# Weight tiles of half a megabyte in seven slots, with the low half written over the landed tile

### What does this kernel compute?

```python
def trunk_layer(x, cx, c, c_ctx, ...):
    sh1, sc1, ga1, sh2, sc2, ga2 = modulation(c, w_mod, b_mod)        # and the same of c_ctx
    u = (rmsnorm(x, g_mix) * (1 + sc1) + sh1) @ w_in                  # and the same of cx
    p, gq, gk, gv, gg, rf, rb, aq, ak, av = split_in(u)
    mix = jnp.concatenate([pool_mixer(p, w_pool, s_pool),
                           gla_output(o_gl, gg, g_gla, x.dtype),      # gated linear attention, both ways
                           latent_attention(ql, k_all, v_all)], axis=-1) @ w_out
    x = x + ga1 * mix
    x = x + ga2 * squared_relu_mlp(rmsnorm(x, g_mlp) * (1 + sc2) + sh2, w_up, w_down)
...
def _gated_deltanet(h, w_in, conv_w, a_log, dt_bias, norm_w, w_out):
    proj = h @ w_in
    qkv = jax.nn.silu(_causal_depthwise_conv(proj[..., :n_qkv], conv_w))
...
def _swiglu(h, w_in, w_out):
    gu = h @ w_in
    return (jax.nn.silu(gu[..., :FFN_HIDDEN]) * gu[..., FFN_HIDDEN:]) @ w_out
```

### Which lines change?

RAW, three slots of 2048 elements a partition, becomes seven slots of 1024. WLO has no memory of its own any more: it is laid over RAW, so that VectorE writes the low part in place of the landed tile. WHI has seven slots too. A tile has half as many rows (two blocks of 128 in products by rows, four in products by columns). A slot is loaded again when TensorE has used its tile. ScalarE and VectorE split up to four tiles ahead of the one whose work they come to, across modulation tiles as well, and the cap on splits during the mixers is gone. Row products have twice as many steps; LAG goes from 3 to 4 of these, VectorE's and GpSimd's lag in the dilated projection from 1 to 2.

```diff
-NRAW = 3
-NW = 2
-LAG = 3
+NS = 7
+AHEAD = 4
+ROWK = 2
+LAG = 4
...
-        RAW = sb("RAW", NRAW * 2048)
-        whi0 = here()
-        WHI = sb("WHI", NW * 2048, F32R)
-        wlo0 = here()
-        WLO = sb("WLO", NW * 2048, F32R)
+        raw0 = here()
+        RAW = sb("RAW", NS * 1024)
+        WLO = alias("WLO", NS * 1024, F32R, raw0)
+        WHI = sb("WHI", NS * 1024, F32R)
...
         def load_weights():
             for t in tiles:
-                if t.i >= NRAW:
-                    had = tiles[t.i - NRAW]
-                    if had.j is None:
-                        sp.wait_ge(pe_gemm, ("used", had.i))
-                    else:
-                        sp.wait_ge(dve_w, ("lo", had.i, 1))
+                if t.i >= NS:
+                    sp.wait_ge(pe_gemm, ("used", t.i - NS))
...
-        def act_splits(upto):
-
-            while act.j <= min(upto, act.cap, len(split_tiles) - 1):
-                t = split_tiles[act.j]
-                for h, a, b in halves_of(t):
-                    act.wait_ge(w_land[t.i % NRAW], t.i)
-                    if t.j >= NW:
-                        act.wait_ge(pe_gemm, ("used", split_tiles[t.j - NW].i))
-                    act.act(t.hi[:, a:b], t.raw[:, a:b], ACT.Copy).then_inc(act_w, ("hi", t.i, h))
+        def act_ahead(t):
+
+            while act.j < len(tiles) and act.j <= t.i + AHEAD:
+                w = tiles[act.j]
+                if w.split:
+                    act.wait_ge(w_land[w.i % NS], w.i)
+                    n = w.nk * w.n
+                    act.act(w.hi[:, 0:n], w.raw[:, 0:n], ACT.Copy).then_inc(act_w, ("hi", w.i))
                 act.j += 1
...
+        def dve_ahead(t):
+
+            while dve.j < len(tiles) and dve.j <= t.i + AHEAD:
+                w = tiles[dve.j]
+                if w.split:
+                    dve.wait_ge(act_w, ("hi", w.i))
+                    n = w.nk * w.n
+                    dve.tt(w.lo[:, 0:n], w.raw[:, 0:n], w.hi[:, 0:n].bitcast(F32), ALU.subtract).then_inc(dve_w, ("lo", w.i))
                 dve.j += 1
...
         def spec(name, idx, k0, nk, c0, n):
-            return [(name, idx, k, min(4, k0 + nk - k), c0, n) for k in range(k0, k0 + nk, 4)]
+            return [(name, idx, k, min(ROWK, k0 + nk - k), c0, n) for k in range(k0, k0 + nk, ROWK)]
...
         def act_mods(ms):
             for m in ms:
+                act_ahead(tile_of["w_mod", chunks[m][0], 6, 512 * chunks[m][1]])
                 act_modulate(m)
...
+        LASTC = 8 // ROWK - 1
+
+        PSTEPS = [[(n, c, ti) for n in NAMES for c in range(LASTC + 1) for ti in tls_of(n, l)] for l in range(2)]
...
         def pe_cols(key, name, idx, c0, t0, nt, need):
-            t = use(name, idx, 0, 8, c0, 256)
-            hi, lo = t.of(t.hi), t.of(t.lo)
+            ts = [use(name, idx, k, 4, c0, 256) for k in (0, 4)]
...
-                if (r := d_given(s - 1)) and r[0] == "qk":
+                if (r := d_given(s - 2)) and r[0] == "qk":
...
-            weave((inv, 20), (rest, 24))
+            weave((inv, 20), (rest, 23))
...
         def solo(l):
-            return 8 + LAG
+            return 4 * (LASTC + 1) + LAG
...
-        def projections_cap(engine, l):
-
-            engine.cap = tile_of["w_in", l, 4, COLS[NAMES[-1]][0]].j
```

More of the change, by code:

```diff
@@ L54, in __init__ @@
     def __init__(self):
-        self.eng, self.held, self.j, self.cap, self.squared = None, {}, 0, 10 ** 9, None
+        self.eng, self.held, self.j, self.squared = None, {}, 0, None
     def begin(self, eng):
-        self.eng, self.held, self.j, self.cap, self.squared = eng, {}, 0, 10 ** 9, None
+        self.eng, self.held, self.j, self.squared = eng, {}, 0, None
     def wait_ge(self, signal, key):
@@ L144, with __init__ @@
 class Tile:
-    def __init__(self, i, j, name, idx, k0, nk, c0, n):
-        self.i, self.j, self.name, self.idx, self.k0, self.nk, self.c0, self.n = i, j, name, idx, k0, nk, c0, n
+    def __init__(self, i, split, name, idx, k0, nk, c0, n):
+        self.i, self.split, self.name, self.idx, self.k0, self.nk, self.c0, self.n = i, split, name, idx, k0, nk, c0, n
     def of(self, ap):
@@ L275, in program @@
                                     "ld_gf", "ld_row", "ld_di", "ld_lm", "ld_xr", "st_out")]
-        w_land = [signal(f"w_land{i}", 16) for i in range(NRAW)]
+        w_land = [signal(f"w_land{i}", 16) for i in range(NS)]
         act_c, dve_c, pe_c, pool_c = [signal(n) for n in ("act_const", "dve_const", "pe_const", "pool_const")]
@@ L315, in wait_free @@
             raise KeyError(had)
-        tiles, split_tiles, tile_of = [], [], {}
+        tiles, tile_of = [], {}
         def use(name, idx, k0, nk, c0, n, split=True):
@@ L323, in use @@
             if key not in tile_of:
-                t = Tile(len(tiles), len(split_tiles) if split else None, *key[:3], nk, c0, n)
+                t = Tile(len(tiles), split, *key[:3], nk, c0, n)
                 tiles.append(t)
[L326 to L331, removed]
+                s = t.i % NS
+                t.raw, t.hi, t.lo = [x[:, 1024 * s:1024 * s + 1024] for x in (RAW, WHI, WLO)]
                 tile_of[key] = t
@@ L336, in load_weights @@
             for t in tiles:
-                if t.i >= NRAW:
-                    had = tiles[t.i - NRAW]
-                    if had.j is None:
-                        sp.wait_ge(pe_gemm, ("used", had.i))
-                    else:
-                        sp.wait_ge(dve_w, ("lo", had.i, 1))
+                if t.i >= NS:
+                    sp.wait_ge(pe_gemm, ("used", t.i - NS))
                 src = T[t.name] if t.name == "pm" else T[t.name][t.idx]
                 src = src[128 * t.k0:128 * (t.k0 + t.nk), t.c0:t.c0 + t.n].rearrange("(k p) n -> p k n", p=128)
-                sp.dma(t.of(t.raw), src).then_inc(w_land[t.i % NRAW], t.i)
@@ L347, in halves_of @@
-        def halves_of(t):
-            n = t.nk * t.n
-            return ((0, 0, n // 2), (1, n // 2, n))
-        def act_splits(upto):
-            while act.j <= min(upto, act.cap, len(split_tiles) - 1):
-                t = split_tiles[act.j]
-                for h, a, b in halves_of(t):
-                    act.wait_ge(w_land[t.i % NRAW], t.i)
-                    if t.j >= NW:
-                        act.wait_ge(pe_gemm, ("used", split_tiles[t.j - NW].i))
-                    act.act(t.hi[:, a:b], t.raw[:, a:b], ACT.Copy).then_inc(act_w, ("hi", t.i, h))
-                act.j += 1
@@ L362, in dve_splits @@
[L362 to L368, removed]
+                sp.dma(t.of(t.raw), src).then_inc(w_land[t.i % NS], t.i)
+        def act_ahead(t):
[5 more added lines that the diff above has]
+                    act.act(w.hi[:, 0:n], w.raw[:, 0:n], ACT.Copy).then_inc(act_w, ("hi", w.i))
+                act.j += 1
@@ L375, in pe_rows, with tile @@
+        def tile(w):
+            return tile_of[w[0], w[1], w[2], w[4]]
         def pe_rows(key, ws, tls, lhs, need):
@@ L386, in pe_rows @@
                         kk = t.k0 - ws[0][2] + k
-                        pe.wait_ge(dve_w, ("lo", t.i, 2 * k // t.nk))
+                        pe.wait_ge(dve_w, ("lo", t.i))
                         need(kk, ti)
@@ L401, in act_rows @@
                     if ti == tls[0]:
-                        act_splits(tile_of[w[0], w[1], w[2], w[4]].j + 1)
+                        act_ahead(tile(w))
                     if c == len(ws) - 1 and evac:
@@ L410, in dve_rows @@
                     if ti == tls[0]:
-                        dve_splits(tile_of[w[0], w[1], w[2], w[4]].j + 1)
+                        dve_ahead(tile(w))
                     if c == len(ws) - 1 and evac:
@@ L437, in pe_modulate @@
             for k0 in (0, 4):
-                t = use("w_mod", l, k0, 4, 512 * ch, 512, False)
-                v = t.of(t.raw)
-                pe.wait_ge(w_land[t.i % NRAW], t.i)
+                ts = [use("w_mod", l, k0 + k, 2, 512 * ch, 512, False) for k in (0, 2)]
+                for t in ts:
+                    pe.wait_ge(w_land[t.i % NS], t.i)
                 for k in range(4):
-                    i = pe.matmul(b[32 * k:32 * k + 32, :], SC2[:, k0 + k, :], v[:, k, :], k0 == 0, k0 == 4)
-                i.then_inc(pe_gemm, ("used", t.i), ("mod", m))
+                    i = pe.matmul(b[32 * k:32 * k + 32, :], SC2[:, k0 + k, :], ts[k // 2].of(ts[k // 2].raw)[:, k % 2, :], k0 == 0, k0 == 4)
+                i.then_inc(pe_gemm, ("used", ts[0].i), ("used", ts[1].i), ("mod", m))
         def act_modulate(m):
@@ L498, in dve_mods @@
             for m in ms:
+                dve_ahead(tile_of["w_mod", chunks[m][0], 6, 512 * chunks[m][1]])
                 yield
@@ L679, in act_start @@
                 act_turned("in0", ti, True)
-            act_splits(1)
+            act_ahead(tile_of["w_in", 0, 0, COLS[NAMES[0]][0]])
         def dve_start():
@@ L706, in dve_start @@
             dve.copy(MU[:, :], AR[:, 2048:3072]).then_inc(dve_c, "mu")
-            dve_splits(1)
+            dve_ahead(tile_of["w_in", 0, 0, COLS[NAMES[0]][0]])
```

(82 more changed lines are left out.)

### What does the profiler show before the change?

One profiled execution on the slowest core, in us unless ns is written; L12 is line 12 of the kernel. 1 busy time (PEld: TensorE's weight loads), 2 busy tenths in 40 slices (PEclk: granted clock), 3 DMA queues, 4 the chain that ended last, 5 costly groups with the idle time before them and its releaser, 6 DMA issues.

```text
span 2177.3 us, 27114 instructions
## 1 busy us (share of the span) xinstructions
PE 1948.7 (90%) x11407; PEld 1646.1 (76%) x11407; DVE 1025.7 (47%) x1519; ACT 810.9 (37%) x1298; POOL 301.8 (14%) x359
## 2 busy tenths in 40 slices
PE   5888789979999998868989977988899999988999
PEld 2676456768888887644788967977789977868997
DVE  2236552253333335255455545764355545575553
ACT  3422232243223234423344534433244434434443
POOL 1003100121212221020111210021200004300000
PEclk8898686789999999978899988999899999999999
DMA  7223332312332322253445543420055554503554
GB/s 267 78 97 141 111 117 78 135 58 78 97 97 97 97 80 87 66 196 107 144 135 194 174 146 97 136 78 20 23 167 175 182 186 157 197 23 116 183 185 135
DMA packets 182069, 268.83 MB, mean 123 GB/s; under 512 B 7606, under 2 KB 102522, under 8 KB 181692
## 3 DMA queue, kind: packets, MB, share of 16 engines
q1 hardware_dynamic: 176740, 257.32, 35.9%
q0 software_dynamic: 1744, 6.03, 0.8%
q10 hardware_dynamic: 3464, 3.75, 0.5%
HBM read 266.03 MB, written 1.05 MB: 123 GB/s over the span
## 4 chain that ended last, share of the span: by engine, by line
PE 77%; DVE 10%; ACT 5%; POOL 2%; DMA 2%; issue 2%; SPq 0%; POOLq 0%; DVEq 0%; ACTq 0%
PE ps L69 74%; PE ps L77 3%; DVE WLO L86 2%; DVE AR L96 2%; DVE AR L86 2%; DMA RAW<-in_w_mod_dram 1%; ACT WHI L80 1%; POOL SM L86 1%; ACT AR L80 1%; POOL XR L86 1%; DVE SM L99 1%; DMA RAW<-in_w_in_dram 1%; DVE TL L86 1%; ACT TH L80 1%; ACT XR L80 1%
## 5 line engine op out<-in xcount | busy, mean ns | idle before, releaser
L86 DVE TENSOR_TENSOR WLO<-RAW,WHI 128x1024 fp32r<-128x1024 f32 (+2 forms) x402 | 470.1, 1211 | 339.1 <-ACT WHI L80 339.0
L80 ACT ACTIVATE WHI<-RAW 128x1024 fp32r<-128x1024 f32 (+2 forms) x402 | 390.0, 1020 | 336.8 <-PE ps L69 319.6
L69 PE MATMUL ps<-TH,WHI 128*128 128x256 f32 (+1 forms) x1408 | 433.7, 308 | 21.1 <-DVE WLO L86 14.1
L69 PE MATMUL ps<-TL,WHI 128*128 128x256 f32 (+1 forms) x1408 | 431.8, 307 | 0.0
L69 PE MATMUL ps<-TH,WLO 128*128 128x256 f32 (+1 forms) x1408 | 431.4, 306 | 0.0
L69 PEld LDWEIGHTS ps<-TH,WHI 128*128 128x128 f32 x1408 | 275.5, 196 | 33.5 <-issue 19.6
L69 PEld LDWEIGHTS ps<-TL,WHI 128*128 128x128 f32 x1408 | 275.4, 196 | 10.1
L69 PEld LDWEIGHTS ps<-TH,WLO 128*128 128x128 f32 x1408 | 275.2, 195 | 10.2
L80 ACT ACTIVATE AR<-ps 128x512 f32<-128x512 f32 (+3 forms) x255 | 120.0, 488 | 420.0 <-PE ps L69 348.0
L69 PE MATMUL ps<-WHI,TH 128*128 128x512 f32 (+3 forms) x624 | 245.5, 393 | 11.7 <-DVE WLO L86 11.2
L69 PE MATMUL ps<-WLO,TH 128*128 128x512 f32 (+3 forms) x624 | 236.8, 379 | 0.0
(11 more groups left out here) (169 smaller groups left out, 2300.6 us busy)
## 6 DMA issues: line engine op xcount, KB each, us to landing
RAW<-in_w_mod_dram SPq DMA_DIRECT2D x48, 1024.0 KB, 6.7
RAW<-in_ffn_w_in_dram SPq DMA_DIRECT2D x44, 1024.0 KB, 5.1
RAW<-in_w_up_dram SPq DMA_DIRECT2D x32, 1024.0 KB, 5.4
RAW<-in_w_down_dram SPq DMA_DIRECT2D x32, 1024.0 KB, 5.1
RAW<-in_ffn_w_out_dram SPq DMA_DIRECT2D x20, 1024.0 KB, 5.0
RAW<-in_dil_w_in_dram SPq DMA_DIRECT2D x18, 1024.0 KB, 5.0
RAW<-in_gdn_w_in_dram SPq DMA_DIRECT2D x16, 1024.0 KB, 5.7
RAW<-in_w_in_dram SPq DMA_DIRECT2D x12, 1024.0 KB, 6.0
```

What stands on the lines that cost most here:

```text
L69: return Made(None if self.eng is None else self.eng.matmul(o, l, r, start=start, stop=stop))
L80: return Made(None if self.eng is None else self.eng.activation(o, i, f, **k))
L86: return Made(None if self.eng is None else self.eng.tensor_tensor(o, a, b, op))
```

### What were the times without the change?

| | before |
|---|---|
| median of 3 runs | 2185.14 us (2180.76 to 2185.57) |
| the profiled execution | 2179.32 us |
| span of the profile | 2177.3 us, granted clock 0.911 |
| PE busy | 1948.7 us (90%) |
| VectorE, ScalarE, GpSimd busy | 1025.7, 810.9, 301.8 us |
| HBM read | 266.03 MB, 123 GB/s over the span |
| PE busy from 599 to 653 us (first MLP) | 54.00 of 54.00 us, clock 1.00 |
| PE busy from 218 to 272 us (first mixers) | 39.87 of 54.00 us, clock 0.64 |
| PE busy from 1306 to 1361 us (delta network) | 43.30 of 55.00 us, clock 0.81 |

### What did the forecast say?

The prediction took TensorE, busy 90% of the span, to bound the kernel. It counted 21 us won less 16 lost, so 5 us, with perhaps 3 or 4 more from finer transfers: 2176 us, range 2140 to 2210.

### What happened to the run time?

The edit cost 0.86% of the run time.

The change makes the kernel slower. The median of 9 runs is 2196.37 us (2185.88 to 2204.19), beside 2180.76 us (2164.53 to 2185.57) for the kernel before on the same chips; the ratio is 1.0086, with a 95% interval of 1.0049 to 1.0123. Ratios here are taken over the single runs in the faster of two states and not of the two medians, which would give 1.0072. The profiled span grew from 2177.3 to 2194.2 us, by 16.9 us.

The account below looks back on a forecast made before the run.

Parts of the forecast that it names:

- the sum: Whole kernel: 21 us won less 16 us lost, so 5 us go from the profiled state.
- projections leave their features less time: Projections: features and banks get less time in microseconds; no size was given.
- the danger in the two layers' mixers: Mixers: ScalarE stands before an absent landing, TensorE stalls behind features; 20 us per layer, 2215 us; slower 0.35.
- 6 matmuls were 2.3 us: Last weight tile of a product: a token tile ends after 6 matmuls of 390 ns, not 12 in 4.7 us.
- Waits for the split: TensorE's waits for WLO, whole span: half of 25.3 us, about 13, goes with splits two megabytes ahead.
- six boundaries: Stage boundaries: split work ahead of residual and normalization is done earlier, some 2.7 us at each, 16 us.
- 8 taken back: Convolution stretch: splits stay the same VectorE work in the same order, taking back perhaps 8 of 29 us.
- finer transfers: Start of the kernel: finer transfers may give 3 or 4 us more.
- Unchanged stretches: Long MLP and SwiGLU stretches: nothing to remove; convolution stretch: period stays about 8 us.
- Closings: Less norm chain hidden: about 5 us at two closings with four token tiles, 1 us at six with two; 16 us.

### Why was the prediction wrong?

The prediction said 2176 us, 0.4% under the 2185.14 us then known for the kernel before, and held slower for possible at 0.35; 2196.37 us was measured, inside its range of 2140 to 2210 but on the other side of the kernel before (2180.76 us on the same chips).

**The main cause was not in the sum.** In the dilated projection a block's transposes follow its sums by LAG steps. Before, that was 3 steps of 12 matmuls, 2.75 us each: 8.2 us. With the change it is 4 steps of 6 matmuls, 1.37 us each: 5.5 us. The norm that has to fit in between took 7.3 us in the trace after (1859.48, the square on ScalarE, to 1866.80, the transposes): 0.61 on ScalarE, 0.70 on VectorE, then on GpSimd 0.21 and 1.64 for the first token tile, 0.82 and 1.64 for the second, and the first one's gain. So TensorE waited about 2 us for each of six pairs of blocks, 12.2 us in all, and lost some more at a lower granted clock (0.95 over the stage, 0.97 before); the stage grew from 125.3 to 140.7 us. With the change and a lag of 6 steps in this stage alone it took 125.5 us, and the kernel came from a ratio of 1.0086 to one of 1.0023 (0.9981 to 1.0065), each beside runs of the kernel before on its own chips. With the lag of the kernel before cut from 3 steps to 2 there, on the old tiles and slots, the kernel was slower by 1.4% (1.0066 to 1.0221), and TensorE waited 16.4 us for the same norms.

**The prediction saw this step and gave it no price.** It said that projections leave their features less time, and added nothing for it; 15.4 us was the price. It placed the danger in the two layers' mixers instead, as ScalarE standing before a landing and TensorE behind the features, at 20 us in each layer. The second layer's mixers became 2.6 us shorter. In the first layer such a landing did come into the chain, that of the output projection's weights (6.82 us at 398.60), which the chain before does not have there: from the same run of 64 matmuls to the long run of the output projection 38.1 us passed (375.56 to 413.68), 32.3 before (379.09 to 411.34). So this danger was real at about 6 us, once. With the old order of work on the new slots the landing stood there too (6.55 us). The price of the dilated projection could have been estimated from the trace before: a square (0.60), a sum (0.68), two means (0.20 each), two powers (1.64 each) and one gain (1.66) are 6.6 us, which fits into 8.2 and not into 5.5. That would have been 1.1 us for each of six pairs, about 7 us, where 12.2 were measured.

**A step was mis-sized.** The prediction took the 390 ns of a matmul's row as the time that it adds, so 6 matmuls were 2.3 us, by which the lag of 4 steps would be 9.4 us and long enough. The chain shows 12 matmuls in 2.76 us, 0.23 us from start to start; the row's 390 ns overlap with the next ones. The Trainium skill, TensorE: Matmul & The Clock Gate, section "Wait — 56ns, not 53.3ns?", puts back-to-back matmuls of 512 columns at 215.7 ns from start to start at 2.4 GHz; the trace's 0.23 us agree within 7%. Had the step been taken from the chain, the lag would have come out at 5.5 us.

**Waits for the split: they went, and paid less than was counted.** Half of TensorE's 25.3 us of waits for low halves was expected to go, and 18.9 went, to 6.4 us. With some 16 us more at six boundaries and 8 taken back the prediction counted 21 us won; the stages that became shorter won 12.3 us together. The reason given, splits made farther ahead, holds in part. With the new slots and the same splits ahead, but the old order of work, TensorE waited 23.8 us for low halves again: in the delta network (14.8 us before, from 1291 to 1572 us) the wait was gone as with the change, but 14.1 us stood in the first layer's projections (100 to 230 us), where the kernel before and the change had none. At the start of the first MLP the chain after shows a landing in the place of the split, since a slot is loaded only when TensorE has used its tile (SyncE waited 1942.5 us for TensorE over the span, 438.3 before):

```profile
497.77 3.75 DMA RAW<-in_w_up_dram
```

The 3 or 4 us that finer transfers might give at the start did not come: TensorE's first matmuls began at 20.97 us, 20.72 before.

**Unchanged stretches: right.** The second MLP took 185.7 us before and 185.4 after. The convolution stretch kept its period of about 8.2 us (low halves at 1367.10, 1375.27 and 1383.45 us), as was said.

**Closings: the mechanism was right.** Less of the norm chain is hidden, since the first of four token tiles leads the last by 3 x 1.37 = 4.1 us instead of 8.2; 5 us were charged for each of two such closings. From the start of the first MLP's long run to its first residual, 331.2 us became 336.9 with the change, and 332.6 with the old order of work on the new slots: 4.3 us for this closing. Without the dilated projection the two profiles would be 1.5 us apart, the change behind, where the sum had it 5 to 9 us ahead; that this is so near is partly luck, as the landing in the first layer was not in the sum, and where 21 us were counted as won 12.3 were.

**What the slots are worth.** With the new slots and the old order of work the kernel took 2152.29 us beside 2167.91 for the kernel before, 0.992 (0.9885 to 0.9955). So the main loss lies in the order that came with the smaller tiles and not in the slots. The size of the gain is less sure than the interval says: all ten runs had a granted clock of 0.918 to 0.925, while of the 19 runs of the kernel before eight had 0.905 to 0.914. Beside the other eleven (0.916 to 0.922, median 2163.78 us) the gain is 11.5 us, near the 13.4 by which five stages were shorter in the profiles. How the part of this gain beyond the dilated projection divides among closings, lags and weaving was not tried.

### What carries over to other kernels?

A lag that is written in steps is a time, and it changes when a step changes: when tiles are halved, work out from the trace how long the chain in the lag takes and how long the new steps last, and set the number from that. Take a step's length from the chain (12 matmuls in 2.76 us), not from the mean of one pipelined instruction (390 ns). A smaller transfer need not mean a smaller step of computation: two small tiles can be used in one step, which kept the gain of the slots here without the loss.

### What did the runs show of the hardware?

The same instructions ran at quite different granted clocks from one run to another. The kernel before, and the one that differs from it only in the dilated projection, have the same program up to there. Their attention in the first layer, to the first output projection, in windows that hold the same 884 matmuls (us, PE, PEld, DVE, ACT, POOL busy, clock, DMA share, GB/s), first the kernel before and then the one with the shorter lag:

```profile
231.00:411.00 180.00, 155.42 (x884) 108.70 (x884) 68.55 (x141) 53.74 (x137) 15.48 (x22) 0.69 0.32 111
```

```profile
234.00:396.00 162.00, 135.98 (x884) 93.26 (x884) 68.55 (x141) 53.65 (x136) 15.47 (x22) 0.79 0.36 124
```

That is 18 us in one stretch, as much as the change's whole effect. The profiles before and after have 0.69 and 0.68 there and can be compared as they stand; those of the changed kernel with the old order of work (0.78) and of the kernel before with the shorter lag cannot without this stretch, and so they were compared by stage above. The runs of the kernel before on the chip of the experiments fall into two groups by the clock of the whole run: eleven with 0.916 to 0.922 took 2158.27 to 2169.1 us, eight with 0.905 to 0.914 took 2179.78 to 2189.7 us. Whether this stretch makes the two groups was not profiled, and no run here shows what decides the clock.

GpSimd was held up by VectorE. GpSimd's operation on 128x8 elements took 0.20 us at 1860.89 and 0.81 us at 1862.89, and it ended at 1863.70, just behind VectorE's subtraction, which ran from 1862.42 to 1863.65 (both after the change):

```profile
1860.89 0.20 POOL L94 TENSOR_SCALAR SM<-SM 128x8 f32<-128x8 f32 x1 [7.56 <-DVE SM L100]
...
1862.89 0.81 POOL L94 TENSOR_SCALAR SM<-SM 128x8 f32<-128x8 f32 x1
```

```profile
1862.42 1.23 DVE L87 TENSOR_TENSOR WLO<-RAW,WHI 128x1024 fp32r<-128x1024 f32 x1 [0.26 <-ACT WHI L81]
```

The Trainium skill, SBUF — State Buffer, section "SBUF: two separate sides", says that a VectorE operation with two SBUF inputs and a GpSimd operation that reads SBUF hold a shared pair of ports for a whole instruction each. The trace agrees: the short operation took 0.61 us longer and ended with the long one. It had this meeting in the chain six times, with a mean of 505 ns for GpSimd's 12 operations and 198 ns before, so it adds about 0.6 us to each 7.3 us of norm.
